# Chunk matrices of an RWKV-7 block kept as 32 by 32 diagonal blocks and multiplied in small TensorE tiles

### What does this kernel compute?

```python
proj = rms_norm(h, norm1_g) @ w_in          # 14 RWKV column groups of 128, then q, k, v of the attention
# RWKV-7, per head: S is 64 x 64, one step per token
def step(S, inp):
    rt, wt, kt, vt, kkt, at = inp
    sa = einsum('bhvk,bhk->bhv', S, -kkt)
    S = S * wt[:, :, None, :] + sa[..., None] * (kkt * at)[:, :, None, :] + vt[..., None] * kt[:, :, None, :]
    return S, einsum('bhvk,bhk->bhv', S, rt)
_, y = lax.scan(step, S0, xs)
...
h = h + concat([y_rwkv, y_diff]) @ w_out
h = h + cross_attn(rms_norm(h, norm2_g), rms_norm(mem, mem_norm_g), wq, wkv, wo)
h = h + moe(rms_norm(h, norm3_g))           # top 4 of 32 experts
out = rms_norm(h, final_g)
```

### Which lines change?

`LGMH`, `XTb` and `Lsb` hold 32 columns per head and matrix in place of 128: only the diagonal blocks. The 128 by 128 products of L, LGMH, MV, z1, z2, z3, Rh and yz become products of 32 by 32 blocks, each placed on its rows and columns of the array with `tile_position`. The LGMH products of a half fill two banks in place of eight, and VectorE masks each bank in one instruction with a new constant, `diagonal`. The order changes too: L follows `in7` directly, both halves' chunk products stand ahead of `in9`, `scores(0)` and `in11` ahead of MV, `in12` stands between z2 and z3, `kv0` after z3. ScalarE's copies and VectorE's steps are put in the same new order, and the first unit's softmax scratch has another place.

```diff
-        LGMH = side(4, NT, NH, 4 * P)
-        XTb = side(8, NT, NH, P)
+        LGMH = side(4, NT, NH, 4 * CH)
+        XTb = side(8, NT, NH, CH)
         Z1 = side(9, NT, NH, P)
-        Lsb = side(9, NT, NH, P)
+        Lsb = side(9, NT, NH, CH)
...
+        diagonal = extra[:, 1568:1696].rearrange("p (a b) -> p a b", a=4)
...
-            for m in range(2):
-                copy(qd[:, 2 * m:2 * m + 2, :], f"in{7 + m}", two)
-            for m in range(2):
-                copy(kd[:, 2 * m:2 * m + 2, :], f"in{9 + m}", two)
-            for i in range(NT):
-                for q in range(2):
-                    copy(Lsb[:, i, q:NH:2, :], f"L{i}{q}", lambda v: v.rearrange("p (h k) -> p h k", h=NP))
-                    taken(act, f"L{i}{q}")
+            copy(qd[:, 0:2, :], "in7", two)
+            for q in range(2):
+                copy(Lsb[:, :, q:NH:2, :], f"L{q}", lambda v: v[:, 0:T].rearrange("p (i h k) -> p i h k", i=NT, h=NP))
+                taken(act, f"L{q}")
...
-                              Lsb[SUB * j:SUB * j + SUB, :, :, SUB * j:SUB * j + SUB].rearrange("a i h b -> a (i h) b"))\
+                              Lsb[SUB * j:SUB * j + SUB, :, :, cols].rearrange("a i h b -> a (i h) b"))\
...
-            for m in (5, 7, 8, 9, 10):
-                turned(f"in{m}", xT)
-
+            turned("in5", xT)
+            turned("in7", xT)
+
+            def in_chunks(i):
+
+                for c in range(P // CH):
+                    yield c, slice(c * CH, (c + 1) * CH), slice(i * P + c * CH, i * P + (c + 1) * CH)
+
+            def halves():
+                for q in range(2):
+                    yield q, slice(q * HD, (q + 1) * HD)
 
             pe.wait_ge(sem("ab_ready"), 1)
-            for i in range(NT):
-                tok = slice(i * P, (i + 1) * P)
-                oL = [begin(pe, f"L{i}{q}") for q in range(2)]
-                for hh in range(NH):
-                    j, q = hh // 2, hh % 2
-                    rows = slice(q * HD, (q + 1) * HD)
-                    ins = t.matmul(oL[q][:, j * P:(j + 1) * P], AR[rows, j, i, 0, :], BT[rows, j, tok], start=True, stop=True)
-                    if j == NP - 1:
-                        done(ins, f"L{i}{q}")
-
-            pe.wait_ge(sem("ops_ready"), 1)
-            for i in range(NT):
+            oL = [begin(pe, f"L{q}") for q in range(2)]
+            for i in range(NT):
+                for j in range(NP):
+                    for c, r, tok in in_chunks(i):
+                        for q, rows in halves():
+                            ins = t.matmul(oL[q][r, (i * NP + j) * CH:(i * NP + j + 1) * CH], AR[rows, j, i, 0, r], BT[rows, j, tok],
+                                           start=True, stop=True, tile_position=(q * HD, c * CH))
+                            if i == NT - 1 and j == NP - 1 and c == P // CH - 1:
+                                done(ins, f"L{q}")
+
+            turned("in8", xT)
+
+            def turn_natural(i):
                 tok = slice(i * P, (i + 1) * P)
                 turn4(f"nat{i}0", [AR[:, j, i, 0, :] for j in range(NP)])
                 turn4(f"nat{i}1", [vT[:, j, tok] for j in range(NP)])
                 turn4(f"nat{i}2", [Bd[:, j, tok] for j in range(NP)])
                 turn4(f"nat{i}3", [Kd[:, j, tok] for j in range(NP)])
-                if i == 0:
-                    natural("in11", xT)
 
             def chunk_products(i):
-                tok = slice(i * P, (i + 1) * P)
-                rows = [slice(q * HD, (q + 1) * HD) for q in range(2)]
+                o = [begin(pe, f"LGMH{i}{q}") for q in range(2)]
                 for j in range(NP):
-                    ar = [AR[r, j, i, :, :].rearrange("p a b -> p (a b)") for r in rows]
-                    o = [begin(pe, f"LGMH{i}{2 * j + q}") for q in range(2)]
-                    for q in range(2):
-                        t.matmul(o[q][:, 0:T], BT[rows[q], j, tok], ar[q], start=True, stop=True)
-                    for q in range(2):
-                        done(t.matmul(o[q][:, T:2 * T], KT[rows[q], j, tok], ar[q], start=True, stop=True), f"LGMH{i}{2 * j + q}")
-
+                    for left, at in ((BT, j * P), (KT, j * P + 2 * CH)):
+                        for c, r, tok in in_chunks(i):
+                            for q, rows in halves():
+                                ins = t.matmul(o[q][r, at:at + 2 * CH], left[rows, j, tok], AR[rows, j, i, :, r],
+                                               start=True, stop=True, tile_position=(q * HD, c * CH))
+                                if j == NP - 1 and left is KT and c == P // CH - 1:
+                                    done(ins, f"LGMH{i}{q}")
+
+            pe.wait_ge(sem("ops_ready"), 1)
+            turn_natural(0)
+            pe.wait_ge(sem("const_ready"), 1)
             chunk_products(0)
-            natural("in12", xT)
-            pe.wait_ge(sem("memT_ready"), 1)
-            turned("kv0", memT)
             chunk_products(1)
+            turned("in9", xT)
+            turn_natural(1)
+            turned("in10", xT)
...
+            for m in range(7, 11):
+                taken(pe, f"in{m}")
+            scores(0)
+            natural("in11", xT)
+            diag = lambda c: (c * CH, c * CH)
+
+            for i in range(NT):
+                taken(pe, f"LGMH{i}0")
+                taken(pe, f"LGMH{i}1")
+                taken(pe, f"nat{i}1")
                 o = begin(pe, f"MV{i}")
                 for hh in range(NH):
-                    if hh == 0:
-                        taken(pe, f"LGMH{i}7")
-                        taken(pe, f"LGMH{i}6")
-                        taken(pe, f"LGMH{i}5")
-                        taken(pe, f"LGMH{i}4")
-                        taken(pe, f"nat{i}1")
-                    ins = t.matmul(o[:, hh * HD:(hh + 1) * HD], LGMH[:, i, hh, 2 * P:3 * P], Vn[:, i, hh * HD:(hh + 1) * HD],
-                                   start=True, stop=True)
+                    col = slice(hh * HD, (hh + 1) * HD)
+                    for c, r, tok in in_chunks(i):
+                        ins = t.matmul(o[r, col], LGMH[r, i, hh, 2 * CH:3 * CH], Vn[r, i, col], start=True, stop=True, tile_position=diag(c))
                 done(ins, f"MV{i}")
             pe.wait_ge(sem("XT_in"), 16 * (P // SUB))
 
...
                     o = begin(pe, f"{nm}{g}")
                     for m in range(4):
                         i, hh = g // 2, 4 * (g % 2) + m
-                        ins = t.matmul(o[:, m * P:(m + 1) * P], left(i, hh), right(i, hh), start=True, stop=True)
+                        for c, r, tok in in_chunks(i):
+                            ins = t.matmul(o[r, m * P:(m + 1) * P], left(r, i, hh), right(r, i, hh), start=True, stop=True,
+                                           tile_position=diag(c))
                     done(ins, f"{nm}{g}")
 
-            pairs("z1", lambda i, hh: XTb[:, i, hh, :], lambda i, hh: Zr[:, i, hh, :], lambda g: taken(pe, f"MV{g // 2}"))
-            for m in range(7, 13):
-                taken(pe, f"in{m}")
-            scores(0)
-            pairs("z2", lambda i, hh: LGMH[:, i, hh, 0:P], lambda i, hh: Z1[:, i, hh, :], lambda g: taken(pe, f"z1{g}"))
-            pairs("z3", lambda i, hh: XTb[:, i, hh, :], lambda i, hh: Z2[:, i, hh, :], lambda g: taken(pe, f"z2{g}"))
+            pairs("z1", lambda r, i, hh: XTb[r, i, hh, :], lambda r, i, hh: Zr[r, i, hh, :], lambda g: taken(pe, f"MV{g // 2}"))
+            pairs("z2", lambda r, i, hh: LGMH[r, i, hh, 0:CH], lambda r, i, hh: Z1[r, i, hh, :], lambda g: taken(pe, f"z1{g}"))
+            natural("in12", xT)
+            pairs("z3", lambda r, i, hh: XTb[r, i, hh, :], lambda r, i, hh: Z2[r, i, hh, :], lambda g: taken(pe, f"z2{g}"))
+            pe.wait_ge(sem("memT_ready"), 1)
+            turned("kv0", memT)
             for q in range(4):
                 taken(pe, f"z3{q}")
-            for i in range(NT):
-                tok = slice(i * P, (i + 1) * P)
-                o = begin(pe, f"Rh{i}")
-                for hh in range(NH):
-                    j, q = hh // 2, hh % 2
-                    ins = t.matmul(o[q * HD:(q + 1) * HD, j * P:(j + 1) * P], Zf[:, i, hh, 0:HD], LGMH[:, i, hh, P:2 * P],
-                                   start=True, stop=True)
-                done(ins, f"Rh{i}")
+            o = [begin(pe, f"Rh{c}") for c in range(P // CH)]
+            for i in range(NT):
+                for j in range(NP):
+                    at = slice((i * NP + j) * CH, (i * NP + j + 1) * CH)
+                    for q, rows in halves():
+                        for c, r, tok in in_chunks(i):
+                            ins = t.matmul(o[c][rows, at], Zf[r, i, 2 * j + q, 0:HD], LGMH[r, i, 2 * j + q, CH:2 * CH],
+                                           start=True, stop=True, tile_position=(c * CH, q * HD))
+                            if i == NT - 1 and j == NP - 1 and q:
...
-                    t.matmul(o[:, hh * HD:(hh + 1) * HD], LGMH[:, i, hh, P:2 * P], Zf[:, i, hh, HD:P], start=True, stop=False)
```

(144 more changed lines are left out.)

### What does the profiler show before the change?

The page is one execution under the profiler, slowest core; times in us unless marked ns, Lnnn a source line. Parts: engine busy times, 40 slices in busy tenths (PEclk is TensorE's granted clock), DMA queues, the critical chain, the costliest instruction groups (busy, mean ns, idle before and its releaser), DMA issues.

```text
span 1262.1 us, 15577 instructions
## 1 busy us (share of the span) xinstructions
PE 1214.0 (96%) x6492; PEld 586.8 (46%) x6492; DVE 321.0 (25%) x782; ACT 198.1 (16%) x372; POOL 14.6 (1%) x52
## 2 busy tenths in 40 slices
PE   7999999999999999999999999999899999999998
PEld 6888888888843333333333333333233333333333
DVE  4754466113222111211211211111111121111112
ACT  2221343012121111111111111111111111111101
POOL 4000000000000000000000000000000000000000
PEclk9999999999999999999999999999999999999999
DMA  9333203773889999999999999999999999999995
GB/s 319 110 140 106 70 3 111 313 301 154 325 338 414 423 414 432 432 432 431 432 432 432 432 431 432 432 432 432 432 432 432 432 432 431 432 432 432 425 427 222
DMA packets 29914, 445.39 MB, mean 353 GB/s; under 512 B 8432, under 2 KB 8816, under 8 KB 11440
## 3 DMA queue, kind: packets, MB, share of 16 engines
q1 hardware_dynamic: 24944, 443.74, 83.7%
q10 hardware_dynamic: 4928, 1.05, 0.4%
HBM read 443.47 MB, written 1.31 MB: 352 GB/s over the span
## 4 chain that ended last, share of the span: by engine, by line
PE 71%; DMA 24%; DVE 2%; ACT 1%; issue 1%; SPq 0%; DVEq 0%; ACTq 0%
PE ps L1475 21%; DMA ring<-in_moe_w 15%; PE ps L1515 14%; PE ps L955 10%; DMA arena<-in_moe_w 9%; PE ps L976 7%; PE ps L1419 4%; PE ps L1393 3%; PE ps L1378 2%; PE ps L1407 1%; ACT arena L903 1%; PE ps L1142 1%; PE ps L983 1%; PE ps L1412 1%; DMA ring<-in_w_in 1%
## 5 line engine op out<-in xcount | busy, mean ns | idle before, releaser
L1475 PE MATMUL ps<-ring,arena 128*64 128x512 f32 x1248 | 273.6, 593 | 13.8 <-DMA ring<-in_moe_w 13.1
L1475 PE MATMUL ps<-arena 128*64 128x512 f32 x792 | 174.0, 593 | 9.4 <-DMA arena<-in_moe_w 9.4
L1475 PEld LDWEIGHTS ps<-ring,arena 128*64 128x64 f32 x1248 | 88.9, 137 | 194.2 <-issue 172.9
L1515 PE MATMUL ps<-ring,arena 128*64 128x512 f32 x576 | 127.7, 595 | 0.0
L895 ACT ACTIVATE arena<-arena 128x512 f32<-128x512 f32 x31 | 19.5, 630 | 679.7 <-DVE arena L2074 679.7
L2074 DVE TENSOR_SCALAR arena<-ps 128x512 f32<-128x512 f32 x31 | 21.4, 692 | 398.1 <-PE ps L1475 398.1
L955 PE MATMUL ps<-arena,ring 128*128 128x256 f32 x480 | 110.4, 391 | 8.4 <-DMA ring<-in_w_in 8.1
L1475 PEld LDWEIGHTS ps<-arena 128*64 128x64 f32 x792 | 56.3, 137 | 124.3 <-issue 109.6
L955 PEld LDWEIGHTS ps<-arena,ring 128*128 128x128 f32 x480 | 93.4, 196 | 23.8 <-issue 9.1
L1515 PE MATMUL ps<-arena 128*64 128x512 f32 x408 | 90.7, 595 | 0.4 <-DMA arena<-in_moe_w 0.4
L2087 DVE COPY arena<-ps 128x512 f32<-128x512 f32 x32 | 22.1, 692 | 234.9 <-PE ps L1515 234.9
(11 more groups left out here) (314 smaller groups left out, 907.0 us busy)
## 6 DMA issues: line engine op xcount, KB each, us to landing
ring<-in_moe_w SPq DMA_DIRECT2D x51, 4096.0 KB, 36.2
arena<-in_moe_w SPq DMA_DIRECT2D x32, 4096.0 KB, 37.4
arena<-in_moe_w SPq DMA_DIRECT2D x12, 2048.0 KB, 27.1
ring<-in_moe_w SPq DMA_DIRECT2D x11, 2048.0 KB, 32.8
ring<-in_w_in SPq DMA_DIRECT2D x12, 1024.0 KB, 4.8
ring<-in_wkv_x SPq DMA_DIRECT2D x8, 1024.0 KB, 4.9
ring<-in_w_out SPq DMA_DIRECT2D x4, 1024.0 KB, 4.8
ring<-in_wq_x SPq DMA_DIRECT2D x4, 1024.0 KB, 7.3
```

Source lines behind the costliest of these rows:

```text
L1475: ins = t.matmul(ps[c * BLK:(c + 1) * BLK, 4 + b, :], xeT[:, col:col + BLK], w(k % 4)[:, f0:f0 + 512], start=False, stop=(k == KC - 1), sk ...
L1515: ins = t.matmul(ps[c * BLK:(c + 1) * BLK, 7, :], src[:, col:col + BLK], w(k // 2)[:, f0:f0 + 512], start=(k == 0), stop=(k == KC - 1), sk ...
```

### How fast was the old version?

| | us |
|---|---|
| measured time, median of 3 (range) | 1263.51 (1262.89 to 1265.05) |
| span of the profiled execution | 1262.1 |
| PE busy | 1214.0 (96%) |
| DVE busy | 321.0 (25%) |
| ACT busy | 198.1 (16%) |
| chain that ended last | PE 71%, DMA 24%, DVE 2%, ACT 1%, issue 1% |

### What happened to the run time?

Change in run time: -0.32%.

The kernel after took 1259.27 us (median of 7 runs, 1257.34 to 1261.86), the kernel before 1263.25 us (median of 7, 1261.44 to 1265.05). The ratio is 0.9968, 95% interval 0.9956 to 0.998: about 4 us faster, where 10.5 us had been forecast.

The account below looks back on a forecast made before the run. The prediction took TensorE as the limit between the first chunk products and the state recurrence. It summed 11 us from small products, plus 2 for pauses, minus 2.5 for the clock, about 10.5 us saved: 1253 us, range 1246 to 1260.

Parts of the forecast that it names:

- TensorE bounds this stretch: Between first chunk products and state recurrence, about 99 to 170 us: TensorE is the limit, busy nearly all the time at full clock.
- small tiles of other rows and columns overlap: In the state products, small tiles on other rows and columns of the array overlap: 120 instructions in 2.26 us, 19 ns each.
- The price of 20 ns for each small matmul: New small products: 1280 instructions at 20 ns take 25.6 us, against 36.8 us for the replaced products, 11 us less.
- its slower case: Small diagonal products don't overlap: 30 ns each, 38.4 us, chunks between at half clock, 4 us more; about 1267 us; slower 0.03.
- The step that failed: Sum over the new small products: 640 products, 1280 instructions at 20 ns, give 25.6 us, 11 us less than before.
- The clock's price: Clock granted is 0.50 for 2 us after small state products; more, longer stretches of small tiles now: 2.5 us taken off.
- 2 us from filling pauses: Dense chunks in the pauses before the second and after the last of the substitution's products should give 2 us more.
- the substitution's way through DRAM: Takes some 32 us from the L products, now starting near 78 us, with some 40 us of other work behind; stays hidden.
- the expert stage: Later loads, released by TensorE's progress, move forward too, so the expert stage doesn't swallow what is saved.

### Why the gain was less than half of the forecast

**Main cause: TensorE ran out of instructions.** The change makes 640 small products out of 160 dense ones, and each is two matmuls with two weight loads. Where many small products stand together they are carried out faster than their instructions arrive. Once TensorE has used up what was fetched ahead, it stops until the next block of 256 is there. The kernel after has 7.1 us of such stops inside the new products (3.34 + 1.66 + 0.33 + 1.81 us). The proof is a pair of runs: 256 small products that nothing reads, added to the kernel before in one stretch, made it 16 us slower (1278.46 against 1262.29 us), with stops 128 matmuls apart and a steady 3.46 us from one group to the next; the same products parted by dense chunks made it 4 us slower (1266.25 us), with no stop among them. In the first of the two, the transfers of instructions, 16 KB each, began 3.5 us apart, and each group of 128 matmuls started 2.3 to 2.4 us behind the beginning of one. And in the kernel after, one dense chunk put between the chunk products of the two halves removed the stop of 3.34 us and brought the kernel to 1254.81 us (0.9944 of before, 0.9926 to 0.9963; the change as it was, 0.9968, 0.9956 to 0.998).

This matches what the Trainium skill says in "Runtime: NRT & Kernel Launch", section "Instruction fetch mechanics", of the unit: instructions are refilled in blocks of 16 KiB, 256 instructions each. The same section holds the cost of crossing a block to be mostly hidden; that agrees where dense chunks part the small products, which then had no stop. Where small products stood together, a stop took 0.3 to 4.7 us, so there the measurement decides.

**The forecast, point by point.**

- That TensorE bounds this stretch, and that small tiles of other rows and columns overlap: right. L fell from 2.1 to 1.22 us, MV from 3.52 to 1.93 us, the chunk products from 10.6 us with their waits to 3.0 us without the stop.
- The price of 20 ns for each small matmul, 25.6 us in all: near in sum, but by luck. Without the stops they took 1.22 + 3.03 + 1.93 + 7.61 + 3.63 + 1.42 + 4.97 = 23.8 us. The price was worked out as 120 state products in 2.26 us, but 120 is the count on the chain of waits; TensorE's timeline has 192 in these 2.26 us, 12 ns each, as shown below. At 12 ns the sum would have been 15 us. What made up for it is the width: at full clock 10 to 15 ns for products of 32 or 64 columns, but 28 ns for the 128-wide ones of z1 to z3, close to the 30 ns that the forecast had kept for its slower case. Those 128 took 3.63 us, as long as the 32 dense ones, so in z small tiles bring nothing.
- The step that failed: 1280 matmuls at 20 ns were added up as if they could stand in any number behind one another. The stops are the missing term, 7.1 us. The kernel before already showed one, a few microseconds behind the products from which the price was taken and in the same kind of products, and it was passed over. TensorE's timeline of the kernel before (start us, us, [idle before]):

```profile
166.74 2.26 PE L1181 MATMUL ps<-arena 32*64 32x64 f32 x192 [0.43 <-DVE arena L1858]
...
171.67 1.57 PE L1181 MATMUL ps<-arena 32*64 32x64 f32 x124
174.71 0.70 PE L1181 MATMUL ps<-arena 32*64 32x64 f32 x20 [1.47 <-issue]
```

- The clock's price, 2.5 us for more stretches at half clock: right in kind and somewhat short. The chunk behind the first stop took 8.79 us, not 6.91; the scores of the next unit 1.88, not 1.06; the values and scores behind the state products 0.69 and 0.93 us more; what stood at half clock before (2.00 us for the second unit's values, 0.95 for the first step) got 1.2 us back. Net 3.1 us. The cause named was the small tiles; what preceded each fall in the kernel after was a stop: with the first stop gone, or 1.90 or 2.42 us long in place of 3.34, the clock did not fall there, and it did not fall behind small products parted by dense chunks. A stop alone doesn't decide it either: the clock fell behind the one of 1.81 us in yz in the kernel after, and stayed up behind one as long at the same place when the first stop was gone. What else decides stays open.
- 2 us from filling pauses before the second and after the last of the substitution's products: about the right size, with one pause misplaced. Before z2 TensorE did not pause; it ran the scores of the first unit for 1.09 us, and that work stayed. The pause after z3, 0.98 us, was filled, and so was one of 0.84 us behind the chunk products of half 1, which the 10.6 us taken for them already held in the main (those products ended at 135.9 us, not at 136.67). Not foreseen: ScalarE, whose copies and exponentials now come closer together, holds the first reading of the state back by 1.26 us.
- That the substitution's way through DRAM stays hidden, and the expert stage doesn't swallow what is gained: right. z1 starts directly behind MV at 121.84 us. With the dense chunk put in, the second step of the recurrence came at 170.5 us (177.0 in the kernel after), and the span was 1251.8 us (1260.1).

The books close within half a microsecond: the stretch from the end of `in7` to the second step of the recurrence, 103.2 us before, less 36.8 us of old products and 1.8 us of pauses, plus 23.8 us of new ones, gives 88.4 us, or 89.2 us with the pause of 0.84 us counted once. The profile has 100.9 us. Stops 7.1, clock 3.1, 0.7 more of a stop in the state products and ScalarE's 1.3 us make 12.2 us, against 11.7 to 12.5 us that are missing.

The two profiles differ by 2.3 us in this stretch, the medians by 4.0 us, with an interval from 2.5 to 5.6 us. Another 1.8 us in the profiles come ahead of the change, where both kernels run the same products and the first chunks were done sooner (`in2` and `in3` at 21.9 us, 23.8 us before); such a difference varies from run to run (`in7` ended at 77.95 us in the kernel before, and at 75.5 and 74.6 us in two runs of it with products added only behind `in7`). Of the 4.2 us that the kernel after was ahead at the second step, 2.0 us are left at the end of its profile: 1.0 us went with a fall of the clock at 342.5 us, 0.4 us came back, and 1.5 us went in the last 45 us, where TensorE waits for the last expert's weights. With the dense chunk put in, 10.7 us ahead at the second step became 10.3 us at the end. So the gain by the mechanism is nearer the lower end of the interval; how much nearer stays open.

### What carries over to other kernels?

Count instructions, and not only busy time, before splitting products into small tiles. 128 small matmuls at once, which are 256 instructions with their loads, had no stop here (L in 1.22 us, MV in 1.93 us); among the new products the first stop came after 164 to 247 in a row, and from then on 256 instructions took about 3.5 us at the least. Put a dense product of few instructions behind every 128 or so small matmuls, as the run at 1254.81 us did. Don't split where the product is as wide as before: with 128 columns four small matmuls took as long as one dense one, 113 ns (3.63 us for 128 and for 32), for four times the instructions. With 64 columns four took 60 ns where a dense one took 110 ns (MV, 1.93 us for 128 and 3.52 us for 32). Read "issue" lines in the chain that ended last with the matmuls between them counted; equal numbers point to the instruction supply.

### What did the runs show of the hardware?

- A block of 256 TensorE instructions arrives every 3.46 us when it is used at once, 13.5 ns for each instruction. This was measured while the granted clock was 0.50, with the array idle for 1.42 us of each period. At full clock there is no such row of stops, but with the dense chunk put between the two halves, three transfers of a block in z1, z2 and right behind them began 3.47 and 3.48 us apart.
- TensorE went on 2.3 to 2.8 us after the transfer of a block had begun, in the stops of the kernel after (89.70 to 92.23 us, 124.18 to 126.57, 127.76 to 130.59, 150.91 to 153.18, 161.41 to 164.11).
- A 1 MB weight load in flight can hold the block up: the same stop was 1.90 us long without one and 2.42 and 3.34 us with one, and the longest stops, 4.08 us (z dense again) and 4.66 us (products added in one stretch), had a load in flight too. In these four the block began as the load ended.
- Small matmuls on 64 by 32 tiles with 64 columns run at 11 ns each at full clock (247 in 2.78 us) and 16 ns at half clock, as long as instructions last.
- The clock fell to 0.50 (1.2 GHz) for 3.4 us behind a stop of 3.34 us, and for 10.2 us in the stretch with three stops; behind single ones of 1.90 and 2.42 us it stayed at full speed, but it fell behind the one of 1.47 us in the kernel before, at 174.7 us.
- Removing one stop can move the next: a kernel with fewer instructions ahead of yz had a stop of 4.08 us there, in place of 1.81 us.
